# Branch products inside the attention groups, a third place in the weight ring, and earlier turns at the layer boundaries

### What is the reference?

```python
for l in range(DEPTH_2):                       # two layers
    h = rmsnorm(x, norm_g[l])
    c = split_columns(h @ w_in[l])
    y_a = dilated_window_attention(...) * silu(c["a_gate"])
    y_b = mla_attention(...)            * silu(c["b_gate"])
    y_c = nsa_attention(...)            * silu(c["c_gate"])   # compressed, selected, window
    y_d = stick_breaking_attention(...) * silu(c["d_gate"])
    merged = 0.0
    for i, y in enumerate((y_a, y_b, y_c, y_d)):
        gate = sigmoid(h @ w_merge[l, i] + b_merge[l, i])
        merged = merged + gate * (y @ w_branch[l, i])
    x = x + merged @ w_out[l]
return rmsnorm(x, final_norm_g)
```

### What was edited?

1. The turns and products of branches 0, 1 (and the turn of branch 3) move from behind the attentions into the groups cmp, slc; two gate blocks that stood there move to the groups behind. Each product's eviction (gate times product) moves with it on VectorE; VectorE adds all the parts itself, where GpSimd made two of the additions.
2. From tile 32 of a layer to tile 15 of the next (and in tiles 0 to 15 of the first) the ring has three places; the third one's high part lies in the arena at `xn_hi`. `ahead` says how many tiles ahead the splits go: 3 there, 2 elsewhere as before.
3. On ScalarE the evictions of gate blocks stand before the second half of a split, and the split that stood ahead of the evictions of blocks 5 and 6 (`feed(13)`) goes.
4. The first turn of each layer's rows stands inside the last rows of the stage before (the dense expert's down projection for the first layer, the output projection for the second), the second turn inside the layer's first rows.

```diff
-        L_TILES, L_BLOCKS = 40, 26
-        W_GATE, W_CMP, W_BRANCH, W_OUT = 14, 23, 32, 36
+        L_TILES, RING_FROM, RING_TO = 40, 32, 16
+        L_BLOCKS = 28
+        W_GATE, W_CMP, W_OUT = 14, 23, 36
+        W_EARLY, W_LATE = 28, 34
...
         def ring_slot(i):
+            n = i - T_LAYERS
+            if n >= RING_FROM or 0 <= n < RING_TO:
+                return (2, 0, 1)[(n - RING_FROM) % L_TILES % 3]
...
+        def ahead(n):
+            return 3 if n + 3 < RING_TO or n >= RING_FROM - 2 else 4 if n in (W_CMP - 2, W_CMP - 1) else 2
...
-                 [(G[10], 0, 3)], [(G[11], 0, 2)], [(G[12], 0, 2)], [(G[13], 0, 2)], [(G[14], 0, 2)], [(G[15], 0, 2)]]
+                 [("turn", 0, 1), (G[10], 0, 3)], [(G[11], 0, 2)], [("turn", 3), ("branch", 0, 0)], [("branch", 1, 0)],
+                 [(G[12], 0, 2)], [(G[13], 0, 2)]]
...
-                   [(G[12], 2, 4)], [(G[13], 2, 3), (G[13], 3, 4)], [(G[14], 2, 4)], [(G[15], 2, 3), (G[15], 3, 4)]]
+                   [("branch", 0, 1)], [("branch", 1, 1, 0, 2), ("branch", 1, 1, 2, 4)],
+                   [(G[12], 2, 4)], [(G[13], 2, 3), (G[13], 3, 4)]]
...
             for t in range(NT):
-                turn_rows_pe(pe, k, xn, t)
                 for i in range(2):
-                    token_rows(pe, TB + i, BB, i, t, act_hi, act_lo, r, rb, turn=k, rows=3 + 2 * l)
+                    token_rows(pe, TB + i, BB, i, t, act_hi, act_lo, r, rb, turn=k, rows=3 + 2 * l,
+                               between=(lambda: turn_rows_pe(pe, k, xn, 1)) if (t, i) == (0, 1) else None)
...
+            filler(G[14])
+            turn_branches(2)
+            filler(G[15])
             for half in range(2):
-                for br in range(4):
...
+                for br in (2, 3):
+                    branch_product(half, br)
-            out_tiles(...)
+            out_tiles(..., (lambda: turn_rows_pe(pe, k + 2, xn, 0)) if l + 1 < LAYERS else None)
```

ScalarE and VectorE around it:

```diff
             evict(6)
             copies(2, 0)
-            feed(13)
             for g in (5, 6):
                 evicted(g)
...
-            for half in range(2):
-                for br in range(4):
...
-                    dve.scalar_tensor_tensor(merged_part(half, br), gate, 1.0, pair(g), ALU.add, ALU.mult)
...
+                if (kind, t) == ("cmp", 0):
+                    turned_low(0, 1)
+                if (kind, t) == ("slc", 0):
+                    turned_low(3)
                 if g + 1 < NG and not PREPARED[g + 1]:
                     begin(g + 1)
+                if kind == "slc":
+                    gated(t, 0)
...
+                if kind == "slc":
+                    gated(t, 1)
+                    feed(W_EARLY + t)
...
+            gated(0, 2)
+            add_part(0, 2)
+            gated(0, 3)
+            add_part(0, 3)
+            gated(1, 2)
+            merged_low(0)
+            add_part(1, 2)
+            gated(1, 3)
+            feed(W_LATE)
+            add_part(1, 3)
+            feed(W_LATE + 1)
             merged_low(1)
```

More of the change, by code:

```diff
@@ L361, in hi_tile @@
         def hi_tile(i):
+            if i >= T_LAYERS and in_third(i):
+                return xn_hi.rearrange("p t n -> p (t n)")
             return whi_third[:, :] if in_third(i) else whi[:, ring_slot(i), :]
@@ L551, in token_tile, with token_rows @@
                 half_used(last, k)
-        def token_rows(pe, i, g, h, t, a_hi, a_lo, r=0, rb=0, halves=2, c0=0, turn=None, rows=None):
+        def token_rows(pe, i, g, h, t, a_hi, a_lo, r=0, rb=0, halves=2, c0=0, turn=None, rows=None, between=None, at=1):
             n = tiles[i][1]
@@ L574, in token_rows @@
                         half_used(last, k)
+                    if k == at and between is not None:
+                        between()
                 return last
@@ L581, in token_rows @@
                     one(k, q)
+            if between is not None:
+                between()
             pe.wait_ge(turned_lo, 4 * turn + 2 * t + h + 1)
@@ L2324, in filler, with step @@
                     n = G.index(i)
-                    feature_tile(pe, TB + i, BB + B_GATE + n // 2, n % 2, act_hi, act_lo, r, rb, k0, k1)
+                    feature_tile(pe, TB + i, BB + gate_block(n // 2), n % 2, act_hi, act_lo, r, rb, k0, k1)
+            def step(what, *parts):
+                if what == "turn":
+                    turn_branches(*parts)
+                elif what == "branch":
+                    branch_product(*parts)
+                else:
+                    filler(what, *parts)
             def turn_heads(b, srcs, width):
@@ L2444, in scores, with turn_branches, branch_product @@
                 last.then_inc(l_scores, 1)
[L2446 to L2450, removed]
+            def turn_branches(*brs):
+                if brs[0] == 2:
+                    pe.wait_ge(l_out, NG + l * NG)
+                else:
+                    pe.wait_ge(l_out, 6 + l * NG)
+                    block_start(pe, BB + B_TURN[brs[0]], rb)
                 for b in brs:
-                    for c in (2 * b, 2 * b + 1):
+                    for cc in range(2):
                         for t in range(NT):
-                            at = c % 2 * SEQ + t * P
-                            last = pe.transpose(bank(4 + b)[:, at:at + P], y_tm[:, t, c * P:(c + 1) * P], ident)
+                            last = pe.transpose(turned_at(b, cc)[:, t * P:(t + 1) * P],
+                                                y_tm[:, t, (2 * b + cc) * P:(2 * b + cc + 1) * P], ident)
                     last.then_inc(turned, 1)
+            def branch_product(half, br, s0=0, s1=4):
+                i, g = TB + branch_tile(half, br), BB + branch_block(half, br)
+                if s0 == 0:
+                    if half == 0:
+                        pe.wait_ge(turned_lo, 4 * k + 4 + TURN_ORDER[br] + 1)
+                    block_start(pe, g, rb)
+                    half_ready(pe, i, 2 * (br % 2), r)
+                for s in range(s0, s1):
+                    for kc in range(2):
+                        at = chunk_at(2 * (br % 2) + kc, 512).start + s * P
+                        for q, (a, b) in enumerate(passes(mid_hi, mid_lo, i)):
+                            last = pe.matmul(pair(g)[:, s * SEQ:(s + 1) * SEQ], b[:, at:at + P],
+                                             a[:, 2 * br + kc, :], start=(kc == 0 and q == 0 and s % 2 == 0),
+                                             stop=(kc == 1 and q == 2), skip_group_check=True)
+                if s1 == 4:
+                    last.then_inc(tile_used, 1)
             prepare("A")
@@ L2471, in layer_pe @@
                 for part in AHEAD[g]:
-                    filler(*part)
+                    step(*part)
                 if g + 1 < NG and not PREPARED[g + 1] and kind != "D":
@@ L2502, in layer_pe @@
                     last.then_inc(l_pv, 1)
+            filler(G[14])
+            turn_branches(2)
+            filler(G[15])
             for half in range(2):
-                for br in range(4):
[L2505 to L2520, removed]
+                for br in (2, 3):
+                    branch_product(half, br)
+            out_tiles(pe, TB + W_OUT, BB + B_LOUT, act_hi, act_lo, lambda h: pe.wait_ge(mid_lo_ready, 2 * l + 4 + h), r, rb,
+                      (lambda: turn_rows_pe(pe, k + 2, xn, 0)) if l + 1 < LAYERS else None)
         def layer_act(act, l):
@@ L2527, in feed @@
             def feed(n, parts=(0, 1)):
-                high(act, TB + n + (4 if n in (W_CMP - 2, W_CMP - 1) else 2), r, parts)
+                high(act, TB + n + ahead(n), r, parts)
             def evict(g):
@@ L2555, in feed_gate @@
                     last.then_inc(block_free[g % 2], 1)
+                if early and last_half:
+                    feed(gate_tile(n), (1,))
             roots_ready(act)
@@ L2680, in copies, with turned_high @@
                 nc.scalar.activation(pTs[0:keys, :], bank(6)[0:keys, :], ACT.Copy).then_inc(l_copied, 1)
+            def turned_high(*brs):
+                for b in brs:
+                    act.wait_ge(turned, 4 * k + 4 + TURN_ORDER[b] + 1)
+                    for cc in range(2):
+                        last = nc.scalar.activation(mid_hi[:, 2 * b + cc, :], turned_at(b, cc), ACT.Copy, scale=0.5)
+                    last.then_inc(turned_hi, 1)
             exps(0)
@@ L2756, in feed @@
             def feed(n, parts=(0, 1)):
[L2757 to L2761, removed]
+                low(dve, TB + n + ahead(n), r, parts)
+            if l == 0:
+                turn_rows_dve(dve, k, act_hi, act_lo, NGAIN, 0, range(4))
+                norm_dve(dve, l + 2, 1)
+                low(dve, TB + 1, r)
+                turn_rows_dve(dve, k, act_hi, act_lo, NGAIN, 0, range(4, NC))
+            else:
+                turn_rows_dve(dve, k, act_hi, act_lo, NGAIN, 0, range(4, NC))
+                norm_dve(dve, l + 2, 1)
+                low(dve, TB + 2, r)
             turn_rows_dve(dve, k, act_hi, act_lo, NGAIN, 1)
+            if l == 0:
```

(70 more changed lines are left out.)

141 lines of the change are left out of this document (68 added, 73 removed).

### What did one profiled run look like?

The page is one execution under the profiler, slowest core; times in us unless marked ns, Lnnn a source line. Parts: engine busy times, 40 slices in busy tenths (PEclk is TensorE's granted clock), DMA queues, the critical chain, the costliest instruction groups (busy, mean ns, idle before and its releaser), DMA issues.

```text
span 1169.9 us, 18881 instructions
## 1 busy us (share of the span) xinstructions
PE 1131.3 (97%) x7741; PEld 982.4 (84%) x7741; DVE 741.8 (63%) x1060; ACT 657.5 (56%) x1096; POOL 49.6 (4%) x59
## 2 busy tenths in 40 slices
PE   8999999999999999999999999999999999999997
PEld 8987799998988787685767878999987888899995
DVE  5758988675999842312276657546696657454686
ACT  5568857744667841222255567456636648556553
POOL 1000000000001100000000000000010000000010
PEclk9999999999999999999999999999999999999999
DMA  9862352454578999999977454344445554435331
GB/s 341 302 209 77 139 181 74 144 180 169 179 266 301 349 379 339 387 388 387 386 279 252 144 180 145 125 156 161 142 145 166 174 181 143 145 108 217 123 131 54
DMA packets 118694, 244.19 MB, mean 209 GB/s; under 512 B 5281, under 2 KB 7489, under 8 KB 117712
## 3 DMA queue, kind: packets, MB, share of 16 engines
q1 hardware_dynamic: 113392, 228.96, 55.3%
q0 software_dynamic: 4160, 11.93, 2.9%
q10 hardware_dynamic: 1056, 2.10, 0.5%
HBM read 237.48 MB, written 9.44 MB: 211 GB/s over the span
## 4 chain that ended last, share of the span: by engine, by line
PE 71%; DVE 16%; ACT 5%; DMA 4%; issue 3%; SPq 0%; POOL 0%; DVEq 0%; POOLq 0%; ACTq 0%
PE psum L624 29%; PE psum L548 12%; DVE weights_low L424 5%; PE psum L563 4%; PE psum L1381 4%; PE psum L1371 3%; PE psum L2499 2%; PE psum L1422 2%; PE psum L2516 2%; PE psum L1361 2%; DMA arena<-pair_inputs,fetched_pairs 1%; PE psum L2436 1%; PE psum L2487 1%; DMA arena<-in_w_expert_gate 1%; DMA arena<-in_w_expert_down 1%
## 5 line engine op out<-in xcount | busy, mean ns | idle before, releaser
L424 DVE TENSOR_TENSOR weights_low<-weights_raw,weights_high 128x1024 fp32r<-128x1024 f32 (+1 forms) x276 | 332.6, 1235 | 142.1 <-ACT weights_high L415 141.4
L415 ACT ACTIVATE weights_high<-weights_raw 128x1024 fp32r<-128x1024 f32 (+1 forms) x276 | 285.4, 1055 | 172.2 <-PE psum L624 67.4
L624 PE MATMUL psum<-act_high,weights_high 128*128 128x256 f32 x928 | 270.2, 291 | 3.0 <-ACT arena L2536 1.7
L624 PE MATMUL psum<-act_high,weights_low 128*128 128x256 f32 x928 | 262.2, 283 | 0.0
L624 PE MATMUL psum<-act_low,weights_high 128*128 128x256 f32 x928 | 262.0, 282 | 0.0
L624 PEld LDWEIGHTS psum<-act_high,weights_high 128*128 128x128 f32 x928 | 177.3, 191 | 9.2 <-issue 4.4
L624 PEld LDWEIGHTS psum<-act_high,weights_low 128*128 128x128 f32 x928 | 177.6, 191 | 0.6 <-issue 0.5
L624 PEld LDWEIGHTS psum<-act_low,weights_high 128*128 128x128 f32 x928 | 177.4, 191 | 0.0
L548 PE MATMUL psum<-weights_high,act_high 128*128 128x512 f32 (+1 forms) x320 | 127.8, 399 | 4.0 <-DVE weights_low L424 4.0
L548 PE MATMUL psum<-weights_high,act_low 128*128 128x512 f32 (+1 forms) x320 | 124.6, 389 | 0.0
L548 PE MATMUL psum<-weights_low,act_high 128*128 128x512 f32 (+1 forms) x320 | 124.5, 389 | 0.0
(11 more groups left out here) (481 smaller groups left out, 2120.2 us busy)
## 6 DMA issues: line engine op xcount, KB each, us to landing
weights_raw<-in_w_in SPq DMA_DIRECT2D x51, 1024.0 KB, 5.1
weights_raw<-in_w_merge SPq DMA_DIRECT2D x32, 1024.0 KB, 5.1
weights_raw<-in_w_expert_gate SPq DMA_DIRECT2D x20, 1024.0 KB, 8.7
weights_raw<-in_w_expert_up SPq DMA_DIRECT2D x20, 1024.0 KB, 8.7
arena<-in_w_expert_down SPq DMA_DIRECT2D x18, 1024.0 KB, 13.4
weights_raw<-in_w_expert_down SPq DMA_DIRECT2D x14, 1024.0 KB, 9.8
weights_raw<-in_w_out SPq DMA_DIRECT2D x12, 1024.0 KB, 5.0
arena<-in_w_expert_gate SPq DMA_DIRECT2D x12, 1024.0 KB, 11.3
```

The lines of the kernel that those rows point to most:

```text
L415: nc.scalar.activation(hi_tile(i)[:, half_at(part, n)], raw_tile(i, n)[:, cols], ACT.Copy)\
L424: dve.tensor_tensor(lo_tile(i)[:, half_at(part, n)], raw_tile(i, n)[:, cols], hi_tile(i)[:, half_at(part, n)].bitcast(f32), ALU.subtract). ...
L624: last = pe.matmul(pair(g)[:, s * SEQ:(s + 1) * SEQ], b[:, k * 512 + s * P:k * 512 + (s + 1) * P], a[:, 4 * h + k, :], start=(h == 0 and k ...
```

### How long did it take before?

| | before |
|---|---|
| median of 3 | 1170.82 us |
| the profiled execution: its own time | 1171.7 us |
| the profiled execution: its span | 1169.9 us |
| granted TensorE clock, mean | 0.997 |
| TensorE matmul busy | 1131.3 us (97%) |
| VectorE busy | 741.8 us (63%) |
| ScalarE busy | 657.5 us (56%) |
| DMA | 244.19 MB, 209 GB/s |

### What was predicted before the run?

The prediction took TensorE to bound the layers, with only idle time to win: 3.0 + 1.2 + 0.5 + 1.2 = 5.9 us, less 0.6 us of new waits. That gave 5.3 us, so 1165.5 us, range 1161.5 to 1170.0.

### What happened to the run time?

The kernel now needs 0.73% less time.

The changed kernel takes 1163.09 us (median of 4, 1161.74 to 1164.91) against 1171.16 us before: 8.07 us or 0.7% less, ratio 0.9927 with a 95% interval of 0.9913 to 0.9941. The four executions fall in two pairs, near 1161.8 and near 1164.7 us, and the median lies in the gap between them, so a difference of a microsecond or two to this kernel is better read from the traces. The forecast was 1165.5 us, 5.3 us less than 1170.82.

What follows compares the result with a forecast made beforehand.

Steps and rivals of the forecast that it cites:

- idle time at the joints of the layers: Between TensorE's matmuls, mostly where one layer hands over to the next: the time that can be won.
- VectorE's queue: Where TensorE leaves the branch products: no free time, as eight evictions, additions and weight splits queue, causing TensorE's idle time.
- The hand-over and the first layer's projection: Around 862 to 904 us, TensorE's waits for split low parts and turned rows: 3.0 of 4.1 us expected back.
- The tail of the second layer: Behind the second layer's branch products, about 1 us of the projection's waits for low parts: 1.2 us counted.
- The entry: Entry to the first layer, one of two 0.9 us waits for the turned rows: 0.5 us counted.
- The evictions behind the removed split: Two waits for the eviction that the removed split was said to precede, 1.7 us in total: 1.2 us counted.
- New waits in the attentions: Turns and products in the attentions need a block freed by VectorE: about 0.6 us set against the gain.
- The warning that eight moved evictions might each cost TensorE 1.2 us: In the attention groups' serial chain: 9.6 us lost against 5.9 won, ending at 1174.5 us; slower by over 0.2%: 0.10.

### Why was the prediction right, and where its steps missed?

The change won 8.1 us where 5.3 us had been forecast (1163.09 against 1165.5 us), faster as expected and inside the range of 1161.5 to 1170.0. The kernel was bound by TensorE, and what could be won was idle time at the joints of the layers: that was right, 7.5 of the 8.9 us by which the traces differ behind the experts stand there. The terms were less good.

**The main cause.** The largest single part is that GpSimd no longer adds branch parts while VectorE splits weights. In the kernel before, a pair of VectorE splits beside GpSimd's second addition took 4.56 us instead of 2.35, in each layer, in a queue without gaps just ahead of the output projection. With GpSimd's additions left out and nothing else changed, the old kernel took 1167.66 against 1171.70 us, and the output projection's first half (two weight tiles, 48 matmuls) fell from 12.62 to 10.98 us; the changed kernel has 10.91. That is 3.4 us in the two layers, of which leaving the additions out gives 3.3. All eleven kernels measured agree: the four in which GpSimd adds take 12.28 to 12.62 us for that half, the seven in which it does not 10.91 to 11.38. The changed kernel with GpSimd's additions kept was not tried. The prediction saw VectorE's queue and called it full for its eight evictions, additions and splits. For the projection's first half that step failed: with four of the eight evictions cut to a sixteenth, it still took 12.46 us. One instruction was stretched by its neighbour there. For one wait the step held: the wait ahead of the projection's first product, from 0.59 to 0.12 us (start to start) in each layer, also went in the old kernel with the four short evictions.

The Trainium skill, page "SBUF — State Buffer", section "Who interferes with whom", says that a VectorE instruction with two SBUF inputs contends with a GpSimd instruction that reads SBUF, and that one with at most one SBUF input, outside the 2-port perf modes, does not; by that rule the split (weights and high part, both in SBUF) is held up and an eviction (one input from PSUM) is not. The trace agrees: 4.56 us for the pair beside the second addition, and 1.22 us, its usual time, for the eviction that started at 852.78 us, in the middle of the first addition (851.50 to 853.91 us).

**The hand-over and the first layer's projection**, forecast at 3.0 of 4.1 us: measured 0.47 + 1.71 + 2.94 = 5.1 us (the wait ahead of the projection's first product, its first half, and the hand-over proper, which runs from its second half to the end of the next layer's first rows), more than the 4.1 that the profile calls idle. The changed kernel has no wait left there. The places were misread too: the prediction put 3.5 us ahead of the projection's products and 0.6 ahead of the next layer's first ones, and the start times put 1.5 us at the projection and 2.6 in the next layer's first rows. The hand-over proper is two causes that add: with the early turns alone put back where they stood it lost 1.83 us, and with the third place of the ring alone in the old kernel it won 1.12. The last microsecond is time that the idle column does not count. These matmuls start 0.23 us apart and are shown as 0.39 us long, so a wait shown as 0.88 us is 1.27 us from start to start, and cost 1.04.

**The tail of the second layer**, forecast at 1.2 us: 0.47 + 1.71 = 2.2 us, the same places as at the first layer's projection. The step had the place right and took only a share of the visible waits.

**The entry**, forecast at 0.5 us of a wait of 0.9: 1.09 us. With the turns put back it came back whole (1.13 us), so the early turns are its cause. They took away both waits behind the turns (0.9 us each), and part came back as longer waits for split weights (1.7 and 0.9 us in the changed kernel), so neither the share of 0.5 nor the whole of one wait was the right measure.

**The evictions behind the removed split**, forecast at 1.2 of 1.7 us: missed. That wait is 1.6 us in the changed kernel, because the removed split stood behind the eviction that TensorE waits for and not in front of it: the eviction starts at 706.35 us and the split at 707.73. The stretches around it win 0.30 and 0.22 us, at a later wait for ScalarE (0.8 us before, 0.4 after, in each layer). With two places in the ring, where the split is back, that wait is 0.8 us again and both stretches have their old length.

**New waits in the attentions**, forecast at 0.6 us lost: there were none of weight. The stretches with the moved products win 0.50 us in each layer, 0.47 of it the wait counted above. The warning that eight moved evictions might each cost TensorE 1.2 us (9.6 us) did not come true. It has a true core: with about 3.9 us more of VectorE work in each layer behind the attentions the changed kernel took 1166.30 us, losing 1.78 us in each layer, so load on VectorE does reach TensorE there.

Added up, the traces give 5.1 + 2.2 + 1.1 + 0.5 us and nothing lost, against a forecast of 3.0 + 1.2 + 0.5 + 1.2 less 0.6. That the total stayed inside the range is in part luck: its largest cause, GpSimd's additions, had no term of its own, and its gain came in under a term for waits at the same place.

**What the parts are to each other.** They do not stand alone. The third place lies over the gates of branches 0 and 1, so it can open before the projection only because their products have moved. The new order in turn needs the place, as far as was tried: with two places and all else new the kernel took 1174.16 us, 11 us over the changed kernel and 2.7 over the old one, partly through where a split then had to stand and partly (1.5 us in its trace, an estimate) through a halved clock behind the longest wait. How the 11 us divide was not tried. That the additions could go to VectorE because half of the evictions had left is argued, and two runs fit it: in the old order with the third place the same move won 1.07 us in the projection and lost 1.11 us in front of it, and in the changed kernel load put back cost 1.78 us in that same stretch. The third place alone in the old order, opened late, won 1.0 us by medians. The medians give 8.1 us for the whole and the traces 10.0, of which 1.1 us arose in code ahead of the change; 8.9 against 8.1 lies within the spread of the changed kernel's runs (1161.74 to 1164.91).

### What carries over to other kernels?

Look for the longest instance of an instruction and not its mean: 2 splits of 276 took 3.4 us instead of 1.2, and only a view by time shows what ran beside them. Moving work to an idle engine can cost the busy one more than doing the work would: the GpSimd addition that met a split held VectorE up for 2.2 us, and the same addition on VectorE takes 1.2. The other one, which met an eviction, cost VectorE nothing, so it is the neighbour that decides: both additions back on VectorE are 2.4 us of work, and in the old order that move won nothing by the traces. Before pricing a move by load, check that the queue's ops have their usual durations there, and that the instruction to be removed really stands ahead of the one that is waited for, and expect that parts of a rearrangement (room in memory, order, who adds) can depend on each other.

### What did the runs show of the hardware that was not expected?

In the kernel before, GpSimd's own addition took 2.41 us in the first half and 3.25 us in the second, where a VectorE split had begun 0.2 us before it, so both engines lost. The split behind that one was shown from 864.33 us on, while the addition ran to 866.67, and took 3.42 us. Apart from such places the chip repeats itself closely: a stretch of 490 matmuls inside each layer's attentions took 57.22 to 57.24 us in all eleven kernels, while the untouched stretch of experts between the 1200th and the 2600th matmul took from 209.2 to 211.2 us. The three longest of these (210.8, 211.2 and 211.2 us) had a granted clock of one half for some 3 us near 296 us of the span, which the others had not. Differences of a microsecond between whole kernels are better read from such marks than from one execution's time.
